# Decoder block on eight cores: the causal convolution split in two, a third PSUM bank for the scan, silu of z from tanh, and a TensorE handover without a common end of stage

### Which function is being tuned?

```python
u = rmsnorm(h, g_mix[i])
proj = u @ w_in[i]
q, k, v, z, xbc, dt_raw, g_a, g_s = jnp.split(proj, offsets, axis=-1)
...
xbc = silu(causal_depthwise_conv(xbc, conv_w[i], conv_b[i]))      # width 4
xs, bm, cm = jnp.split(xbc, [D_INNER, D_INNER + SSM_GROUPS * D_STATE], axis=-1)
dt = softplus(dt_raw + dt_bias[i])
y = ssd_chunked(xh, dt, a_neg, bm, cm)                            # chunks of 128
y = (y + d_skip[i][:, None] * xh).reshape(b, s, D_INNER)
y = rmsnorm(y * silu(z), g_ssd[i], SSM_NORM_EPS)
out_s = y @ w_ssd_br[i]
merged = sigmoid(g_a) * out_a + sigmoid(g_s) * out_s
h = h + merged @ w_o[i]
...
```

### What was edited?

The convolution of the main part is issued in two halves of two taps, the second a tick later; its silu on ScalarE moves by a tick. The scan's output ring gets bank 2 as a third bank, and the projection ring of the stage goes from three banks to two. For z, ScalarE computes tanh(z/2) and VectorE forms (tanh + 1) * z in a new instruction that also frees the bank; factors of 0.5 and 0.25 make up for it. z blocks are handled in the tick that follows each, no longer in pairs. TensorE drains but does not wait for the others at the stage's end; it waits for the last use of each kind of bank, for the gated z before the first SSD branch projection, and for the square sums before the first sum over partitions.

```diff
--- before.py
+++ after.py
@@ -397,6 +397,7 @@
         s_y = sem("ssd_y")
         s_sm = sem("ssd_sdecay")
         s_sb = sem("ssd_sbf")
+        s_zt = sem("z_tanh")
         s_vg = sem("z_gained")
         s_zs = sem("z_square_sum")
         s_v = sem("z_gated")
@@ -422,7 +423,7 @@
         sct = Banks(pb[4:7], s_sc, {"act": s_sc_act})
         ddb = Banks(pb[3:5], s_dd, {"act": s_dd_act})
         mbb = Banks(pb[5:6], s_mb, {"dve": s_mb_dve})
-        yrb = Banks(pb[6:8], s_yr, {"act": s_yr_act, "dve": s_yr_dve})
+        yrb = Banks([pb[2], pb[6], pb[7]], s_yr, {"act": s_yr_act, "dve": s_yr_dve})
         ptb = Banks(pb[7:8], s_pt, {"act": s_pt_act})
         pvb = Banks(pb[3:4], s_pv, {"act": s_pv_act})
         PLAN = []
@@ -465,16 +466,16 @@
         ssd_at = lambda u: (u // (2 * NT), u % (2 * NT) // 2, u % 2)
         XT = max(NX + NZ, T0 + NSQ + 6) + 4
         kth = lambda u: u // 2
-        z_tick = lambda i: NX + i // 2 * 2 + 1
+        z_tick = lambda i: NX + i
         def z_ready(i):
 
             fb, tg = zunits[i]
             u = fb // 4 * 2 * NT + 2 * (tg * TPG + TPG - 1) + fb % 4 // 2
-            return max(z_tick(i) + 1 + i % 2, T0 + u + 6), u
+            return max(z_tick(i) + 1, T0 + u + 6), u
         V_TICK = {}
         for i in range(NZ):
             V_TICK[max(z_ready(i)[0], (max(V_TICK) + 1) if V_TICK else 0)] = i
-        DTM = {"raw": 1, "a": 2, "cum": 4, "cs": 5, "sub": 6, "exp": 7, "mul": 8}
+        DTM = {"raw": 0, "a": 2, "cum": 4, "cs": 5, "sub": 6, "exp": 7, "mul": 8}
 
         quarter = lambda what, pc: [(what, pc, cb, tg) for cb in range(2) for tg in range(NG)]
         MERGE = ([u for pc in range(4) for what in ("gs", "sb") for u in quarter(what, pc)]
@@ -635,7 +636,7 @@
                     if fb % 2 == 0 and tg == 0:
                         wch[("z", fb // 2)] = chunk(("z", fb // 2), "w_in", 0, KC, OFF_Z + fb * 128, OFF_Z + fb * 128 + 256)
                     w, ci = wch[("z", fb // 2)]
-                    proj(("z", i), "act", w, fb % 2, KC, UT, tg)
+                    proj(("z", i), "dve", w, fb % 2, KC, UT, tg)
                     if fb % 2 == 1 and tg == NG - 1:
                         end_chunk(ci)
 
@@ -743,7 +744,7 @@
                 barrier(e, "pe", 1)
 
 
-                acc.use(pb[0:3])
+                acc.use(pb[0:2])
                 dtproj("m", UT)
                 for t in range(XT):
                     u = t - T0
@@ -768,7 +769,7 @@
                         if ssd_at(u)[2] == 0:
                             ssd_tokens(u)
                         ssd_decays(u)
-                barrier(e, "pe", 2)
+                e.drain().then_inc(s_end["pe"], 1)
 
                 def scores(n, half):
 
@@ -797,6 +798,11 @@
                                        rhs=PT[n % 2][:, :, kb, :], start=(kb == 0), stop=(kb == 1))
                     ins.then_inc(s_pv, 1)
 
+
+                e.wait_ge(s_acc_dve, acc.freed(("z", NZ - 1)))
+                e.wait_ge(s_dd_act, NSQ)
+                e.wait_ge(s_mb_dve, NSQ // 2)
+                e.wait_ge(s_yr_dve, yrb.freed(("y", NSQ - 1)))
                 acc.use(pb[0:3])
                 for t, (what, pc, cb, tg) in enumerate(MERGE):
                     name, off, nk, src, by = {"ga": ("w_in", OFF_GA, KC, UT, "act"), "ab": ("w_attn_br", 0, 8, attnT, "dve"),
@@ -805,12 +811,15 @@
                         w, ci = chunk((what, pc), name, 0, nk, off + pc * 256, off + (pc + 1) * 256)
                     if t < NQUAD:
                         scores(t, 0)
+                    if what == "sb" and pc == 0 and cb == 0 and tg == 0:
+                        e.wait_ge(s_vg, NZ)
                     if what == "ab" and t == NQUAD + 4:
                         e.wait_ge(s_pv_act, NQUAD)
                     proj((what, pc, cb, tg), by, w, cb, nk, src, tg)
                     if t < NQUAD:
                         scores(t, 1)
                     if t < NG:
+                        e.wait_ge(s_zs, NZ)
                         bk = claim(ptb, ("ssq", t), "act")
                         e.matmul(out=bk[:, 0:MW], lhsT=C("ones"), rhs=rstd[:, t * MW:(t + 1) * MW], start=True, stop=True).then_inc(s_pt, 1)
                     if 0 <= t - 2 < NQUAD:
@@ -1084,7 +1093,7 @@
                     e.wait_ge(s_act, step.up(ins))
                     e.activation(out=eD[u % 2].rearrange("p h l -> p (h l)"), in_=bk[:, 0:512], func=AF.Exp, scale=-1.0).then_inc(s_dd_act, 1)
 
-                def zsilu(i):
+                def ztanh(i):
                     e.wait_ge(s_acc, acc.filled(("z", i)))
                     if i >= 4:
                         e.wait_ge(s_vg, i - 3)
@@ -1092,7 +1101,7 @@
                     else:
                         e.wait_ge(s_conv, CONV0["m"] + 24)
                         e.wait_ge(s_silu, CONV0["m"] + 24)
-                    e.activation(out=szb[i % 4], in_=acc.bank(("z", i))[:, 0:MW], func=AF.Silu).then_inc(s_acc_act, 1)
+                    e.activation(out=szb[i % 4], in_=acc.bank(("z", i))[:, 0:MW], func=AF.Tanh, scale=0.5).then_inc(s_zt, 1)
 
                 def zsquare(i):
                     e.wait_ge(s_v, i + 1)
@@ -1117,13 +1126,12 @@
                         zsquare(V_TICK[t - 1])
                     if t < NX:
                         evac("m", t, conv_m)
-                        if conv_m_units[t][1] == 0 and t >= NG:
-                            silu("m", conv_m_units[t - 1][0], conv_m)
-                    elif t == NX:
+                        if conv_m_units[t][1] == 1 and t >= NG:
+                            silu("m", conv_m_units[t - 2][0], conv_m)
+                    if t == NX:
                         silu("m", conv_m_units[NX - 1][0], conv_m)
-                    elif t < NX + NZ and (t - NX) % 2 == 1:
-                        zsilu(t - NX - 1)
-                        zsilu(t - NX)
+                    if NX <= t < NX + NZ:
+                        ztanh(t - NX)
                     if t == DTM["raw"]:
                         e.wait_ge(s_dt1, 5)
                         e.activation(out=dtv_m[:, 7, :, :], in_=dtv_m[:, 7, :, :], func=AF.Exp).then_inc(s_dt2, 1)
@@ -1176,7 +1184,7 @@
                         exps(t - 1)
                     if t < NG:
                         e.wait_ge(s_pt, ptb.filled(("ssq", t)))
-                        e.activation(out=rstd[:, t * MW:(t + 1) * MW], in_=ptb.bank(("ssq", t))[:, 0:MW], func=AF.Sqrt, scale=1.0 / D, bias=C("epss")).then_inc(s_pt_act, 1)
+                        e.activation(out=rstd[:, t * MW:(t + 1) * MW], in_=ptb.bank(("ssq", t))[:, 0:MW], func=AF.Sqrt, scale=0.25 / D, bias=C("epss")).then_inc(s_pt_act, 1)
                     key = (what, pc, cb, tg)
                     if what in ("ab", "sb"):
                         taken[(cb, tg)] = key
@@ -1283,6 +1291,29 @@
                     e.wait_ge(s_aux_dve, aux.freed(rkey))
                     e.tensor_tensor(out=dst, in0=r1[:, 0:ncols], in1=r2[:, 0:ncols], op=ALU.add).then_inc(s_rope, 1)
 
+                def conv_half(n, p, o):
+
+                    blk, tg = conv_m_units[n]
+                    b = CONV0["m"] + conv_m_blocks.index(blk)
+                    cw = lambda j: C("convw", blk * 4 + j, blk * 4 + j + 1)
+                    e.wait_ge(s_acc_act, acc.freed(("xbc", "m", n)))
+                    e.wait_ge(s_halo, b + 1)
+                    if b - 2 >= CONV0["m"]:
+                        e.wait_ge(s_silu, b - 1)
+                    chain(e.tensor_scalar(out=o, in0=p[:, 0:TK], scalar1=cw(0), scalar2=None, op0=ALU.mult))
+                    step.up(e.scalar_tensor_tensor(out=o, in0=p[:, 1:1 + TK], scalar=cw(1), in1=o, op0=ALU.mult, op1=ALU.add))
+
+                def conv_rest(n):
+                    blk, tg = conv_m_units[n]
+                    if tg < NG - 1:
+                        return
+                    b = CONV0["m"] + conv_m_blocks.index(blk)
+                    p, o = conv_m[0][b % 2], conv_m[1][b % 2]
+                    cw = lambda j: C("convw", blk * 4 + j, blk * 4 + j + 1)
+                    e.wait_ge(s_dve, step.n)
+                    chain(e.scalar_tensor_tensor(out=o, in0=p[:, 2:2 + TK], scalar=cw(2), in1=o, op0=ALU.mult, op1=ALU.add))
+                    e.scalar_tensor_tensor(out=o, in0=p[:, 3:3 + TK], scalar=cw(3), in1=o, op0=ALU.mult, op1=ALU.add).then_inc(s_conv, 1)
+
                 def conv(tag, n, bufs):
 
                     blk, tg = (conv_p_units if tag == "p" else conv_m_units)[n]
@@ -1290,6 +1321,9 @@
                         return
                     b = CONV0[tag] + (conv_p_blocks if tag == "p" else conv_m_blocks).index(blk)
                     p, o = bufs[0][b % 2], bufs[1][b % 2]
+                    if tag == "m":
+                        conv_half(n, p, o)
+                        return
                     cw = lambda j: C("convw", blk * 4 + j, blk * 4 + j + 1)
                     e.wait_ge(s_acc_act, acc.freed(("xbc", tag, n)))
                     if tag == "m":
@@ -1432,11 +1466,16 @@
                 def zgate(i):
```

(13 more changed lines are left out.)

### What does the profiler show before the change?

How to read it: one execution, slowest core, us unless ns; L and a number is a source line. 1 busy time by engine, 2 the same in 40 slices (tenths; PEclk the granted TensorE clock), 3 DMA queues, 4 the chain that set the end, 5 groups by cost and what they waited for, 6 DMA issues and landing times.

```text
span 2555.5 us, 34425 instructions; the slowest of 8 cores (2550.6 to 2555.5 us)
## 1 busy us (share of the span) xinstructions
PE 2330.4 (91%) x11906; PEld 1102.3 (43%) x11906; DVE 1199.0 (47%) x1964; ACT 797.7 (31%) x1590; POOL 357.5 (14%) x422
## 2 busy tenths in 40 slices
PE   5799798777788699999999999999999999999995
PEld 3444444333344344444444444444444444444442
DVE  4658554667767666622223334132232321323768
ACT  2363213767798766611111110000000000011332
POOL 0000000011023300000002421202111111023400
PEclk8899899888899899999999999999999999999997
DMA  8655524112122032134447428343334434464503
GB/s 245 136 128 132 101 52 83 34 34 50 34 40 44 18 66 51 34 67 82 75 88 174 99 52 131 67 83 73 77 72 77 83 66 83 77 105 76 90 1 132
DMA packets 35193, 205.29 MB, mean 80 GB/s; under 512 B 4176, under 2 KB 6608, under 8 KB 14544
## 3 DMA queue, kind: packets, MB, share of 16 engines
q0 software_dynamic: 23936, 159.13, 34.6%
q1 hardware_dynamic: 11088, 43.96, 5.3%
HBM read 352.62 MB, written 8.39 MB: 141 GB/s over the span
## 4 chain that ended last, share of the span: by engine, by line
PE 78%; DVE 9%; ACT 6%; issue 5%; DMA 0%; DVEq 0%; ACTq 0%; POOLq 0%; SPq 0%; POOL 0%
PE pb L531 57%; PE pb L862 12%; DVE arena L1301 4%; ACT pb L1083 1%; DVE arena L1299 1%; PE pb L697 1%; ACT arena L1069 1%; PE pb L779 1%; ACT L1069 1%; DVE arena L1322 1%; ACT arena L964 1%; PE pb L796 1%; PE pb L788 1%; PE pb L777 1%; ACT arena L1016 1%
## 5 line engine op out<-in xcount | busy, mean ns | idle before, releaser
L531 PE MATMUL pb<-arena 128*128 128x512 bf16 x7872 | 1768.3, 385 | 28.0 <-DVE arena L1322 18.4
L531 PEld LDWEIGHTS pb<-arena 128*128 128x128 bf16 x7872 | 773.5, 99 | 965.2 <-issue 89.6
L862 PE MATMUL pb<-arena 128*128 128x512 bf16 x1408 | 304.9, 379 | 6.7 <-DVE arena L1574 6.7
L1217 ACT ACTIVATE arena<-pb 128x512 f32<-128x512 f32 x88 | 52.2, 598 | 784.5 <-DVE pb L1554 784.4
L862 PEld LDWEIGHTS pb<-arena 128*128 128x128 bf16 x1408 | 137.3, 98 | 174.2 <-issue 9.5
L1538 DVE TENSOR_TENSOR arena<-pb,arena 128x512 f32<-128x512 f32 x192 | 132.8, 692 | 153.4 <-PE pb L862 153.0
L1554 DVE TENSOR_TENSOR pb<-pb,arena 128x512 f32<-128x512 f32 x120 | 83.5, 699 | 253.0 <-PE pb L531 252.3
L1301 DVE SCALAR_TENSOR_TENSOR arena<-arena 128x1024 f32<-128x1024 f32 x132 | 178.6, 1353 | 14.8 <-DVE arena L1301 0.9
L1574 DVE TENSOR_TENSOR arena<-pb,arena 128x512 bf16<-128x512 f32 x88 | 60.9, 692 | 244.4 <-PE pb L531 244.4
L1755 POOL TENSOR_TENSOR arena<-arena 128x512 f32<-128x512 f32 x88 | 111.1, 1264 | 234.1 <-ACT arena L1217 234.1
L1187 ACT ACTIVATE arena<-pb 128x512 f32<-128x512 f32 x64 | 38.2, 597 | 244.9 <-PE pb L531 244.8
(11 more groups left out here) (205 smaller groups left out, 1945.3 us busy)
## 6 DMA issues: line engine op xcount, KB each, us to landing
arena<-w_in POOLq DMA_DIRECT2D x56, 1024.0 KB, 9.1
arena<-w_gate POOLq DMA_DIRECT2D x22, 1024.0 KB, 9.0
arena<-w_up POOLq DMA_DIRECT2D x22, 1024.0 KB, 9.0
arena<-w_down POOLq DMA_DIRECT2D x20, 1024.0 KB, 8.8
arena<-xpq SPq DMA_DIRECT2D x4, 2048.0 KB, 23.8
arena<-xq SPq DMA_DIRECT2D x4, 2048.0 KB, 13.5
arena<-x SPq DMA_DIRECT2D x8, 1024.0 KB, 11.3
arena<-w_ssd_br POOLq DMA_DIRECT2D x8, 1024.0 KB, 9.2
```

The costliest lines, as they stand in the source:

```text
L531: ins = e.matmul(out=bk[:, 0:MW], lhsT=wb[:, k, cb * 128:(cb + 1) * 128], rhs=(src[k][:, tg * MW:(tg + 1) * MW] if src is MG else src[:, k ...
L862: ins = e.matmul(out=bk[:, 0:MW], lhsT=wdn[:, k, cb * 128:(cb + 1) * 128], rhs=ACTT[:, ring + k, tg * MW:(tg + 1) * MW], start=(k == 0), s ...
```

### How long did it take before?

| | |
|---|---|
| time, median of 3 runs | 2556.72 us (2554.88 to 2557.14) |
| profiled execution: time, span of slowest core | 2557.05 us, 2555.5 us |
| TensorE busy over the span | 2330.4 us (91%) |
| 500 to 700 us (xBC with scan): TensorE, VectorE, ScalarE busy of 200 us; granted clock | 153.40, 143.37, 140.13; 0.85 |
| 740 to 860 us (z with scan): the same of 120 us | 99.89, 87.38, 108.51; 0.99 |
| 865 to 925 us (handover to the merge): the same of 60 us | 41.63, 39.25, 34.09; 0.86 |

### Faster or slower?

New time over old: 0.9879, so faster.

The changed kernel takes 2526.07 us (median) against 2556.93 us for the kernel before, run beside it: a ratio of 0.9879, 95% interval 0.9859 to 0.9898, so 31 us faster. The forecast was 2506 us, 51 us faster.

What follows compares the result with a forecast made beforehand. It took VectorE's work plus gaps to bound the xBC and z pairs; 41 + 8 + 7 = 56 us saved, less a few us for new waits on two projection banks, gave 2506 us, between 2480 and 2532 us.

Steps and rivals of the forecast that it cites:

- The handover: At the stage's end: TensorE projects one gate block under its 13.4 us wait, so about 7 us go.
- The cause is order, not load: Where xBC is projected: 5.3 us of convolution precede the scan output TensorE awaits; splitting it, with a third bank, saves 41 us.
- The figure of 12.4 us: xBC pair after the change: set by VectorE's 10.6 us of work plus some 1.8 us of gaps.
- 1.8 us of gaps: xBC pair: idle time between dependent VectorE instructions, some 1.8 us a pair, added to 10.6 us busy.
- The z stretch: Where z is projected: table loads go, VectorE then sets about 10.9 us a pair, saving 8 us over 16 pairs.
- this danger: z's bank freed late, two banks: pairs 2 us longer, convolution's waits merely move, about 2580 us; chance of slower 0.04.
- The clock: Granted clock, 0.85 in xBC: may recover a little, but TensorE doesn't bound that stretch then; falls less at the handover.

### Why the direction was right and the size was not

The kernel became 31 us faster, from 2556.9 to 2526.1 us, where 51 us were forecast. The cause of the gain is that TensorE waits less in three places. They are sized here on the slowest core of the two traces, by the starts of the same instructions in both; 3.7 us more lie ahead of the stage, in code that is unchanged.

- **The xBC stretch with its end, 16 us, the largest part.** The time per pair of scan units (two ticks) fell from 14.93 to 14.16 us, which is 10.8 us in 14 pairs, and the passage to the z stretch by 5.0 us. The pair does not owe this to the split convolution nor to the third scan bank: with both taken back the kernel took 2515.4 us and the pair 14.24 us. In the ticks of xBC that kernel differs from the one before only in the earlier dt addition, which by itself left the pair at 14.92 us, and in the place of silu in ScalarE's queue. So this place is the cause, by elimination; the kernel before with silu alone moved was not run. Before, silu came in the tick after its convolution was issued and ScalarE sat idle for it (12.4 us in 9 times between 500 and 640 us); now it comes when the convolution is long done, and this wait is all but gone. The taps also take 1.28 us each now instead of 1.49, as they no longer run beside GpSimd's work, even when all four are issued together. Which of the two counts was not separated. In another kernel, with silu still later and the convolution whole, the last tap took 1.82 us on average and the pair was no longer for it (12.70 us), which speaks against the taps. The 5.0 us of the passage are open: z's new form begins there, and no run tells its share from silu's.
- **The dt addition a tick earlier, 6 to 7 us.** The kernel before with this one number changed took 2550.1 instead of 2556.3 us. TensorE had waited 6.6 us in the stage's third projection of xBC for a bank whose reader, the dt addition, stood behind a whole convolution in VectorE's queue. The forecast did not count it at all.
- **The handover, 6 us.** In the kernel before TensorE waited 13.4 us for the other engines; now the first projection of the merge and its scores run under the end of VectorE's and GpSimd's z work. The scores begin 9.2 us earlier after the last state copies, and 3.1 us of it are lost again before the attention weights are scaled. TensorE still stops 2.5 us for the last square sum, as the forecast said, which had 7 us for this step and was right. In the changed kernel the common end would cost more: with TensorE made to wait for the other engines again it waited 15.0 us and the kernel took 2536.3 us, 10.3 us longer.

Point by point:

**"The cause is order, not load", the convolution's burst on VectorE, 41 us.** This is the step that failed. The trace of before does show TensorE waiting 47 us for VectorE's scan output, with 5.3 us of convolution in VectorE's queue, and those waits did go, but another wait in the same loop came last at once. The pair was said to be set then by VectorE, at 12.4 us. It came to 14.16 us, by a loop through ScalarE's queue: evacuation, table load, silu, table load, exponentials, state copy, and TensorE waited 45.8 us for that copy. With silu put behind the copy and nothing else altered, the pair was 12.69 us, the wait 1.0 us and the kernel 2505.7 us, 20 us faster. What was missed is that the change itself moved silu ahead of the copy on ScalarE's queue; this term was put at nothing. Nor is the split what is needed: in the changed kernel with the convolution whole the time is 2524.8 us, and with silu behind the copy as well it is 2502.8 us.

The figure of 12.4 us is near what was measured once silu was out of the way, but in part by luck. Its 10.6 us of VectorE's work hold (118 of 140 us busy, 10.7 us a pair). Its 1.8 us of gaps are worked out from no row; the rows of before show some 0.6 us a pair (5.0 + 2.8 us idle in 13.5 pairs). And between 500 and 640 us TensorE then waited about as long for ScalarE's exponentials (9.9 us) as for VectorE's addition to the state (11.6 us), so VectorE alone is not shown to set that pair. That 2505.7 us is also the time that was forecast is chance: that kernel still has the loss in z, and has the dt addition's gain, which the forecast lacked.

**The z stretch, 8 us.** The forecast was 10.9 us a pair, from VectorE's work; measured 11.61, where it had been 11.55. The table loads went, and with them TensorE's wait for the state copy in this stretch, as forecast. The Trainium skill, "ScalarE: Activation LUTs", section "Table sets: the hidden batching unit", lists tanh in the set of exp; the trace agrees, with no table load between 710 and 830 us where there had been 21 of 1.28 us. But the bank of a z block is now freed by VectorE's product one tick later, and there are two such banks, not three: TensorE's projections waited 12.7 us for it in 120 us. With three projection banks and two scan banks the pair was 10.70 us and the kernel 2514.6 us, 11.5 us faster; VectorE was then busy 9.7 us a pair (127.3 of 140 us), as the forecast had it, so its sum for this stretch was right and only the banks were missed. The forecast named this danger, and took only a few us off the sum for it. Shortening VectorE's last z instruction to one column instead gave 6.7 us, which fits either account.

**The sum.** The two misses lie in different stretches and add up: with silu behind the copy and the banks as before, the kernel took 2491.9 us, which is 34 us under the changed kernel and 65 us under the one before. Against the kernel before, its gain by the same marks is 38.5 us in the xBC stretch with its start and end, 9.7 in z, 7.9 at the handover and 6.7 at the dt addition; the forecast had 41, 8, 7 and nothing. So its sizes fit a kernel with both misses taken out. They lost 34 us together, more than the 20 us by which the forecast was off, mainly because the dt addition's 7 us were not in it and 5 us had been taken off the sum for waits on the banks. That kernel has no third scan bank, however, on which the forecast had counted.

**The clock.** It was forecast to recover a little, and not to matter. The granted clock in 500 to 640 us was 0.84 before and 0.85 after; with silu behind the copy it was 0.90 there, with TensorE waiting less. In the changed kernel the projection after a 3.2 us wait took 4.19 us and the next one 3.62.

### What carries over to other kernels?

When one wait is removed, walk the whole loop through every engine's queue and ask which item comes last next: here an activation with its two table loads, moved by one tick, stood ahead of the copy that TensorE waited for, and with it behind that copy the kernel was 20 us faster. A bank taken from one ring for another must be judged in every stretch that shares it; here the bank given to the scan left the xBC pair as it was (14.16 us with it, 14.15 without), and its loss to the projections made each z pair 0.9 us longer, 11.5 us in all. And single waits at the edges of a stage (6.6 us for a bank behind a long queue, 13.4 us at a common end) are cheap to take away: they gave 6 us and, by the marks, 6 us.

### What did the hardware show beyond that?

Some VectorE instructions stretch when GpSimd runs. In the rows of the z stretch above, two scan updates that take 0.61 us elsewhere last 2.15 us, until 763.97, while GpSimd issues a DMA from 761.92 to 762.51 and adds squares from 762.53 to 763.80; the product that frees the bank starts only then. Between 700 and 900 us a scan update that met no such addition took 0.35 us, and every one that took over 0.5 us ended 0.15 to 0.16 us behind the end of a GpSimd instruction. A scan update reads two operands from SBUF. The new z product, which reads one of its operands from PSUM, took 0.67 to 0.68 us in all its 28 executions there, beside GpSimd's work or not. The Trainium skill, "SBUF — State Buffer", section "SBUF: two separate sides", describes a port pair shared by the two that one of them holds for a whole instruction. The trace agrees with that: the ends follow GpSimd's by a fixed time. It means that GpSimd's work in this stretch adds to VectorE's round trip; how much of the pair that is was not measured.
